# Pads of 16 bytes between the SBUF rows that TensorE reads, in a float32r decoder layer

### What is the reference?

```python
u = rmsnorm(h, g_mix[l])
z = u @ w_in[l]                       # 2048 x 7184
...                                   # 8 HGRN2 heads, 4 GLA heads: chunked gated recurrences
y = jnp.concatenate([y_h, y_g], axis=-1).astype(h.dtype)
h = h + y @ w_out[l]
m = rmsnorm(h, g_mlp[l]) @ w_up[l]
h = h + jnp.square(jax.nn.relu(m)) @ w_down[l]
gate = jax.nn.sigmoid(rmsnorm(h, g_ple[l]) @ w_pg[l])
h = h + gate * (p[l] @ w_pp[l])
return rmsnorm(h, g_final)
```

### What was edited?

The rows of `u_hi` are 4 floats (16 bytes) longer, so row k begins 16k bytes off its place before. The same is done to each of the seven rows of `forms`, to one of the two halves of `xs`, and to the two slots of `w_hi` and of `w_lo`: the slots are 32 bytes apart from one another (beyond their length), and `w_lo` lies 16 bytes beyond `w_hi`. `region1` is rounded up to a multiple of 64 bytes. No instruction is added, removed or moved.

```diff
+SKEW = 4
...
         region0 = -(-nc.sbuf_base // 64) * 64
-        u_hi = sb("u_hi", [P, KT, S], F32R)
+        u_hi = sb("u_hi", [P, KT, S + SKEW], F32R)[:, :, 0:S]
         u_lo = sb("u_lo", [P, KT, S], F32R)
         w_raw = sb("w_raw", [P, 2, D])
-        w_hi = sb("w_hi", [P, 2, D], F32R)
-        w_lo = sb("w_lo", [P, 2, D], F32R)
+        w_parts = sb("w_parts", [P, 2 * 2 * (D + 2 * SKEW) + 4 * SKEW], F32R)
+        w_hi = w_parts[:, 0:2 * (D + 2 * SKEW)].rearrange("q (s c) -> q s c", s=2)[:, :, 0:D]
+        w_lo = w_parts[:, 2 * (D + 2 * SKEW) + SKEW:4 * (D + 2 * SKEW) + SKEW].rearrange("q (s c) -> q s c", s=2)[:, :, 0:D]
...
-        region1 = nc.sbuf_base
+        region1 = -(-nc.sbuf_base // 64) * 64
...
-        forms = at("forms", region0, [P, PRODUCTS, 2, 4 * HALF], F32R)
+        forms = at("forms", region0, [P, PRODUCTS, 8 * HALF + SKEW], F32R)[:, :, 0:8 * HALF]\
+            .rearrange("q f (l s) -> q f l s", l=2)
...
-        xs = at("xs", region0, [P, 2, 4, 2, 2, 2, HALF], F32R)
+        xs = at("xs", region0, [P, 2 * KT * (S + SKEW) + 8 * D], F32R)
...
+        def xs_pair(n):
+
+            first, step = n * (D + SKEW), KT * (S + SKEW) - n * SKEW
+            return xs[:, first:first + 2 * step].rearrange("q (a c) -> q a c", a=2)[:, :, 0:8 * HALF]
+
         def form_up(j, i, lo):
...
-            return xs[:, (j - 2) // 2, i // 2, j % 2, i % 2, lo, :]
+            first = ((j % 2 * 2 + i % 2) * 2 + lo) * HALF
+            return xs_pair(i // 2)[:, (j - 2) // 2, first:first + HALF]
 
         def x_sum_form(i, lo):
 
-            return xs[:, :, i // 2, :, i % 2, lo, :]
+            return xs_pair(i // 2).rearrange("q a (b c l s) -> q a b c l s", b=2, c=2, l=2)[:, :, :, i % 2, lo, :]
```

### What did one profiled run look like?

The page is one execution under the profiler, slowest core; times in us unless marked ns, Lnnn a source line. Parts: engine busy times, 40 slices in busy tenths (PEclk is TensorE's granted clock), DMA queues, the critical chain, the costliest instruction groups (busy, mean ns, idle before and its releaser), DMA issues.

```text
span 2427.2 us, 34799 instructions
## 1 busy us (share of the span) xinstructions
PE 2396.7 (99%) x13375; PEld 2083.6 (86%) x13375; DVE 1940.0 (80%) x2589; ACT 1203.2 (50%) x1787; POOL 50.1 (2%) x79
## 2 busy tenths in 40 slices
PE   8999999999999999999999999999999999999997
PEld 7888888888777888999999999988888888888885
DVE  6777777788887447988888888899999999995456
ACT  6444444444445235666666666643333333345345
POOL 4000000000000000000000000000000000000111
PEclk9999999999999999999999999999999999999999
DMA  6322323333224234666666666697564575633322
GB/s 176 87 77 79 86 71 84 87 85 81 78 75 149 88 131 137 183 203 201 199 198 199 197 196 196 199 354 259 197 232 161 190 257 195 229 132 115 112 86 98
DMA packets 381406, 373.71 MB, mean 154 GB/s; under 512 B 5532, under 2 KB 311352, under 8 KB 379224
## 3 DMA queue, kind: packets, MB, share of 16 engines
q1 hardware_dynamic: 381240, 371.88, 48.0%
q10 hardware_dynamic: 32, 0.01, 0.0%
HBM read 304.76 MB, written 67.11 MB: 153 GB/s over the span
## 4 chain that ended last, share of the span: by engine, by line
PE 62%; DVE 4%; ACT 1%; issue 1%; DMA 0%; DVEq 0%; ACTq 0%; SPq 0%
PE bank L2341 20%; PE bank L2343 20%; PE bank L2342 20%; DVE w_lo L2082 1%; DVE h L2128 0%; DVE w_lo L1945 0%; ACT w_hi L1161 0%; DVE w_lo L2219 0%; PE bank L2728 0%; DMA ring<-in_w_down 0%; PE bank L2623 0%; DVE gate_e L2245 0%; DVE h L2248 0%; PE bank L2419 0%; ACT gate_inv L1373 0%
## 5 line engine op out<-in xcount | busy, mean ns | idle before, releaser
L2341 PE MATMUL bank<-u_hi,w_hi 128*128 128x512 f32 x896 | 366.1, 409 | 2.7 <-DVE w_lo L1484 2.1
L2343 PE MATMUL bank<-u_hi,w_lo 128*128 128x512 f32 x896 | 350.2, 391 | 0.0
L2341 PE MATMUL bank<-w_hi,forms 128*128 128x512 f32 x896 | 349.5, 390 | 0.4 <-DVE h L2128 0.4
L2342 PE MATMUL bank<-u_lo,w_hi 128*128 128x512 f32 x896 | 349.8, 390 | 0.0
L2343 PE MATMUL bank<-w_hi,forms 128*128 128x512 f32 x896 | 348.6, 389 | 0.0
L2342 PE MATMUL bank<-w_lo,forms 128*128 128x512 f32 x896 | 348.6, 389 | 0.0
L2341 PE MATMUL bank<-xs,w_hi 128*128 128x256 f32 x1024 | 289.9, 283 | 1.3 <-DVE w_lo L1945 1.0
L2342 PE MATMUL bank<-xs,w_hi 128*128 128x256 f32 x1024 | 289.6, 283 | 0.0
L2343 PE MATMUL bank<-xs,w_lo 128*128 128x256 f32 x1024 | 289.5, 283 | 0.0
L1291 ACT ACTIVATE w_hi<-ring 128x1024 fp32r<-128x1024 f32 x124 | 132.0, 1066 | 214.8 <-PE bank L2343 140.9
L1484 DVE TENSOR_TENSOR w_lo<-w_raw,w_hi 128x2048 fp32r<-128x2048 f32 x70 | 160.1, 2287 | 63.6 <-ACT w_hi L892 63.5
(11 more groups left out here) (315 smaller groups left out, 5246.5 us busy)
## 6 DMA issues: line engine op xcount, KB each, us to landing
w_raw<-in_w_in SPq DMA_DIRECT2D x56, 1024.0 KB, 5.6
forms_scratch<-stage SPq DMA_DIRECT2D x32, 1792.0 KB, 11.2
forms<-forms_scratch SPq DMA_DIRECT2D x56, 1024.0 KB, 7.8
ring<-in_w_down SPq DMA_DIRECT2D x39, 1024.0 KB, 5.2
w_raw<-in_w_up SPq DMA_DIRECT2D x32, 1024.0 KB, 7.7
raw<-in_w_up SPq DMA_DIRECT2D x32, 1024.0 KB, 7.6
w_raw<-in_w_down SPq DMA_DIRECT2D x25, 1024.0 KB, 5.4
ring<-in_w_pg SPq DMA_DIRECT2D x18, 1024.0 KB, 5.0
```

Of the source, the lines that this page charges most:

```text
L2341: pe.matmul(ps, whi, xhi, start=start, stop=False, skip_group_check=shared)
L2342: pe.matmul(ps, whi, xlo, start=False, stop=False, skip_group_check=shared)
L2343: return pe.matmul(ps, wlo, xhi, start=False, stop=stop, skip_group_check=shared)
```

### How fast was the old version?

| | before |
|---|---|
| time, median of 2 (range) | 2428.81 us (2427.96 to 2429.66) |
| span of the profiled execution | 2427.2 us |
| TensorE matmul busy | 2396.7 us (99%), 13375 instructions |
| TensorE weight load busy | 2083.6 us (86%) |
| VectorE busy | 1940.0 us (80%) |
| ScalarE busy | 1203.2 us (50%) |
| granted TensorE clock, 40 slices | 9 tenths or more in all |

### What was predicted before the run?

TensorE was taken to bound the kernel in every stage the pads touch. A gain of 16 us, or 23 us with better steps, against a possible loss of 4 us, led to 2405 us, most likely between 2340 and 2435.

### Faster or slower?

Slower: a run takes 0.67% more time than it did.

| | before | after |
|---|---|---|
| time, median of 2 (range) | 2428.81 us (2427.96 to 2429.66) | 2445.26 us (2445.14 to 2445.39) |
| ratio after / before, 95% interval | | 1.0067 [1.005, 1.0083] |
| span of the profiled execution | 2427.2 us | 2443.6 us |

The change makes the kernel slower by 0.7%, some 16 us. First the busy line of the page after; its columns are engine, busy us, share of the span, instructions.

The account below looks back on a forecast made before the run.

Parts of the forecast that it names:

- the part of a matmul that its columns do not explain: Between matmul starts in up: of 120.0 ns for 256 columns, about 15 ns; all of it would be near 140 us.
- the gain of all 9,200 matmuls on padded rows: Matmuls on u_hi, forms and xs: 1.7 ns less for each of roughly 9,200, in sum 16 us.
- The gain over xs: Matmuls over xs in up, 120.0 ns apart: 1.7 ns less each once padded, as over xd; one half stays unpadded.
- The loss on xd and x11: Rounding region1 may take their present 1.7 ns from 2,300 matmuls on xd and x11, 4 us.
- The strongest way to the other side: Rows off a 64-byte boundary cost each read, say 1.7 ns on all 9,200 and on xd: 2448 us.
- 2.5 ns of gain if steps of 16 bytes do better than one common offset: Matmuls on u_hi, forms and xs: some 2.5 ns each in place of 1.7 ns, in sum 23 us.

### Why was the prediction wrong?

The main cause of the measured outcome: the pads displace the two operands of a matmul, the loaded and the streaming one, against each other modulo 256 bytes, and TensorE then loses an even distance between starts. At 512 columns this costs (226.8 to 230.4 ns in down, 227.6 to 231.7 in the mixer; 21.5 us over all), at 256 columns it gives (119.9 to 118.1 ns over the sum forms of up; 3.9 us over all), and this kernel has more time in products of 512 columns. It is shown by layout alone: with all pads taken out and w_lo moved by 256 bytes the kernel took 2430.8 us (226.5 ns in down), with w_lo moved by 128 bytes 2457.1 us (233.1 ns), other tiles and all instructions being the same. Either half of the change by itself slowed the kernel as well: the pads of the slots alone took 2447.5 us, those of the rows alone 2451.3 us.

- The prediction said that TensorE bounds the kernel and that only the part of a matmul that its columns do not explain can change. That was right: VectorE and ScalarE took the same time to 0.1% (1940.0 and 1940.4 us for VectorE), and the distances between starts sum to 16.5 us more where the spans differ by 16.4. That part was put at 15 ns, from a window of down that held short transposes; at 226.7 and 120.0 ns it is 13 ns, by the same subtraction.
- The step that failed: the prediction read 1.7 ns from two stretches of up before the change (120.0 ns over xs, 118.3 ns over the displaced xd, both of 256 columns) and took it as the gain of all 9,200 matmuls on padded rows, of which two thirds have 512 columns. At 512 columns a displacement has the other sign. The trace of before showed it: in the gate stage, blocks of 512 columns took 226.7 ns with loaded tiles in region0 and 233.3 ns with tiles in region1, turn by turn. These rows would have turned the forecast to slower. With these matmuls cut into two of 256 columns the order was reversed, 120.0 against 116.7 ns.
- The gain over xs was forecast at 1.7 ns and came out at 1.8 ns on average (369.5 to 364.1 us). The loss on xd and x11, which lie in region1, was put at up to 4 us and was 1.5 us: region1 rounded to 64 bytes is still displaced modulo 256. The two kernels that had region1 and all slots on multiples of 256 showed the full loss, 118.3 to 120.0 ns.
- The strongest way to the other side was given as 2448 us, for another reason: rows that begin off a 64-byte boundary should cost each read a little. That it came within 3 us of the result is chance. With all slots on multiples of 64 bytes, 64 apart, down still took 230.4 ns, and xs, off the boundary, became faster.
- The prediction allowed 2.5 ns of gain if steps of 16 bytes do better than one common offset. At 512 columns neither gained: in down the steps of the change took 230.1 ns and one constant displacement of 32 bytes 233.1, where it was 226.5. At 256 columns the steps gained less, 118.3 against 117.6 ns over all of up, where it was 119.2.

The Trainium skill, "TensorE: Matmul & The Clock Gate", section "Back-to-back issue gap", gives an isolated matmul 518 cycles for 512 columns and 262 for 256 at 2.4 GHz, about 216 and 109 ns, with no term for where operands lie; the float32r matmuls of this case never came down to that in a steady stretch (226.7 and 113.3 ns at best), and the place of the operands moved them by up to 6.6 ns.

What stays open: why the even distance is lost, and why the sign turns between 256 and 512 columns. Not shown is that equal offsets are enough: wherever the even distance held throughout, both operands lay on multiples of 256 bytes counted from region0, or the loaded one 16 bytes past one, and no run had both displaced by the same amount. How finely offsets count is known only in part: with the pads of the rows alone, the matmuls of down whose loaded row lay 16 bytes off kept 226.9 ns, those at 32 to 96 bytes took 231.8 to 234.0. Which of the two operands meets which is also open: with w_lo 128 bytes off, in the mixer the step from hi x hi to hi x lo, neither of which uses w_lo, kept 227 ns, but in down all three steps took 230 to 236 ns, also the one whose own and next operands are equal.

### What carries over to other kernels?

Where TensorE runs without a wait, compare the distances between matmul starts, not their recorded lengths, and do so for each shape before a figure is carried from one stage to another; an existing accident of layout, as region1 here, is a free experiment. For float32r products with 512 streaming columns keep loaded and streaming tiles on multiples of 256 bytes from one start, as in the kernels here that kept 226.7 ns; pads are worth a trial only for products of 256 columns, and only if the tiles that they share with wider products stay where they were.

### What did the runs show of the hardware?

Float32r matmuls on a 128 x 128 loaded tile, in a steady stretch at a granted clock of 1.00 (the level of 2.4 GHz): 226.7 ns for 512 columns and 120.0 ns for 256 with all operands on multiples of 256 bytes counted from region0, 106.7 ns apart for 256 columns and so 13.3 ns beyond the columns in both. Displaced by 32 to 224 bytes: 230 to 234 ns on average at 512 columns, 116 to 119 ns at 256, with single stretches at 113.3 ns (weights at 64 and 192 bytes), 6.6 ns beyond the columns. A displacement of 256 bytes kept the even distance, and so did 16 bytes between the loaded rows and the weights of down (226.9 ns on average, beside 233.1 at 32 bytes). The gate blocks of before took and lost it at once as the tiles changed, from 226.7 to 233.3 ns and back; in down an equal row behind one displaced by 96 bytes needed eight matmuls. Where equal and displaced operands took turns from one matmul to the next, the equal ones lost it too (232.3 ns in the mixer with the pads of the rows alone).
